# Feed-forward in chunks of tiles, with attention and cross attention of other tiles beside it

**Profile.** One profiled execution on the slowest core, in us unless ns is written; L12 is line 12 of the kernel. 1 busy time (PEld: TensorE's weight loads), 2 busy tenths in 40 slices (PEclk: granted clock), 3 DMA queues, 4 the chain that ended last, 5 costly groups with the idle time before them and its releaser, 6 DMA issues.

```text
span 2032.3 us, 24372 instructions; the slowest of 8 cores (2002.3 to 2032.3 us)
## 1 busy us (share of the span) xinstructions
PE 1870.1 (92%) x8362; PEld 786.6 (39%) x8362; DVE 982.1 (48%) x1414; ACT 614.3 (30%) x912; POOL 109.2 (5%) x203
## 2 busy tenths in 40 slices
PE   5899999999879999999987898987989989999995
PEld 1344544444324444444433232322234434444442
DVE  2342456636634424242455775765764353243346
ACT  3312111113552010101024664653754341101114
POOL 0011100010000000000000000000000000010000
PEclk8999999999979999999998999988999989999998
DMA  9147544372321222222310001003012023233333
GB/s 245 38 61 131 94 98 91 73 98 38 83 104 32 41 38 39 33 45 31 48 32 1 21 1 52 1 9 95 1 32 42 7 35 55 45 52 57 48 48 124
DMA packets 58414, 112.57 MB, mean 55 GB/s; under 512 B 22448, under 2 KB 35248, under 8 KB 55088
## 3 DMA queue, kind: packets, MB, share of 16 engines
q0 software_dynamic: 36720, 65.78, 21.2%
q1 hardware_dynamic: 21568, 45.16, 6.8%
HBM read 163.05 MB, written 13.63 MB: 87 GB/s over the span
## 4 chain that ended last, share of the span: by engine, by line
PE 81%; DVE 8%; ACT 5%; issue 3%; DMA 2%; SPq 1%; DVEq 0%; ACTq 0%; POOLq 0%
PE ps L403 81%; DVE arena L411 6%; ACT arena L407 3%; DVE arena L421 2%; ACT L407 1%; DMA arena<-wo_s 1%; DMA arena<-smallc 1%; ACT arena L427 0%; SPq L220 0%; DMA arena<-wdl 0%; DVEq L204 0%; SPq L435 0%; ACTq L204 0%; DVE arena L429 0%; DVEq L171 0%
## 5 line engine op out<-in xcount | busy, mean ns | idle before, releaser
L403 PE MATMUL ps<-arena 128*128 128x512 bf16 (+3 forms) x8362 | 1870.1, 382 | 150.4 <-DVE arena L411 46.2
L403 PEld LDWEIGHTS ps<-arena 128*128 128x128 bf16 (+1 forms) x8362 | 786.6, 99 | 1233.3 <-issue 418.6
L407 ACT ACTIVATE arena<-ps 128x512 bf16<-128x512 f32 (+5 forms) x500 | 357.7, 724 | 1067.3 <-PE ps L403 999.9
L411 DVE TENSOR_TENSOR arena<-ps,arena 128x512 bf16<-128x512 f32 (+1 forms) x342 | 234.5, 691 | 686.6 <-PE ps L403 618.3
L421 DVE SCALAR_TENSOR_TENSOR arena<-ps,arena 128x512 f32<-128x512 f32 (+1 forms) x445 | 302.4, 691 | 146.2 <-PE ps L403 132.3
L411 DVE TENSOR_TENSOR arena<-arena 128x1024 f32<-128x1024 f32 (+8 forms) x258 | 241.0, 951 | 62.7 <-ACT arena L407 31.7
L421 DVE SCALAR_TENSOR_TENSOR arena<-arena 128x512 bf16<-128x512 f32 (+2 forms) x245 | 166.4, 730 | 80.9 <-ACT arena L407 61.1
L407 ACT ACTIVATE arena<-arena 128x512 bf16<-128x512 f32 (+2 forms) x294 | 166.9, 620 | 121.5 <-DVE arena L421 61.9
L435 POOL DMA_DIRECT2D arena<-wgu x66 | 35.1, 533 | 973.3 <-PE ps L403 952.7
L435 POOL DMA_DIRECT2D arena<-wd x96 | 51.2, 535 | 306.3 <-PE ps L403 302.1
L427 ACT CAST arena<-ps 128x512 bf16<-128x512 f32 x42 | 24.6, 586 | 103.8 <-PE ps L403 103.2
(11 more groups left out here) (16 smaller groups left out, 18.6 us busy)
## 6 DMA issues: line engine op xcount, KB each, us to landing
arena<-wgu POOLq DMA_DIRECT2D x66, 512.0 KB, 5.2
arena<-wd POOLq DMA_DIRECT2D x96, 160.0 KB, 3.2
arena<-x SPq DMA_DIRECT2D x14, 1024.0 KB, 12.3
arena<-wo_s SPq DMA_DIRECT2D x24, 256.0 KB, 2.6
outT<-arena SPq DMA_DIRECT2D x6, 1024.0 KB, 3.9
arena<-w_mkv POOLq DMA_DIRECT2D x8, 512.0 KB, 6.8
tab_s<-arena SPq DMA_DIRECT2D x16, 256.0 KB, 2.2
arena<-tab_s SPq DMA_DIRECT2D x16, 256.0 KB, 2.7
```

What stands on the lines that cost most here:

```text
L403: S.add("pe", lambda e: e.matmul(out, lhsT=lhsT, rhs=rhs, start=start, stop=stop), reads, writes, cost=c)
L407: S.add("act", lambda e: e.activation(out=out, in_=in_, func=func, **kw), reads, writes, cost=0.17 + cols(out) * 0.00085, table=table)
L411: S.add(eng, lambda e: e.tensor_tensor(out=out, in0=in0, in1=in1, op=op), reads, writes, cost=c)
```

**Starting point.**

- time, median of 3 runs (lowest to highest): 2036.63 us (2035.08 to 2037.96)
- the profiled execution's own time: 2034.19 us
- its span on the slowest core, 7: 2032.3 us
- spans of the even cores / of the odd cores: 2002.3 to 2006.5 / 2023.9 to 2032.3 us
- mean granted TensorE clock, core 7: 0.962
- busy, core 7: PE / DVE / ACT / POOL: 1870.1 / 982.1 / 614.3 / 109.2 us
- chain that ended last: PE / DVE / ACT / issue / DMA: 81 / 8 / 5 / 3 / 2 %
- DMA, HBM read and written: 112.57 MB moved; 163.05 MB, 13.63 MB

**Reference program.**

```python
h = h + 0.5 * swiglu(rmsnorm(h, ffn1_norm), ffn1_w_gate, ffn1_w_up, ffn1_w_down)
z = rmsnorm(h, mix_norm) @ w_in
c_q, c_kv, k_rope, z_pool = jnp.split(z, split_pts, axis=-1)
a = mla_group(c_q, c_kv, k_rope, ...)      # 4 heads, causal, softmax, keys 128 + 64 rotary
p = pool_group(z_pool, pool_w, pool_scale) # trailing means over 2, 4, 8, 16 tokens
h = h + jnp.concatenate([a, p], axis=-1) @ w_out
h = h + memory_cross_attention(rmsnorm(h, xattn_norm), rmsnorm(mem, mem_norm), w_mq, w_mkv, w_mo)
h = h + 0.5 * swiglu(rmsnorm(h, ffn2_norm), ffn2_w_gate, ffn2_w_up, ffn2_w_down)
out = rmsnorm(h, final_norm)

def swiglu(x, w_gate, w_up, w_down):
    return (jax.nn.silu(x @ w_gate) * (x @ w_up)) @ w_down

def memory_cross_attention(hn, memn, w_mq, w_mkv, w_mo):   # 4 heads of 256
    q = hn @ w_mq
    k, v = split(memn @ w_mkv)
    return softmax(q @ k.T / 16) @ v @ w_mo
```

**Modification.** The stages become chunks of feed-forward, run one after the other as the main stream: on the odd core first feed-forward of tiles 0 to 2, 3 to 5 and 6 to 7, second feed-forward of tile 5, and of 6 to 7; on the even core 0 to 2 and 3 to 4, twice. Everything else is a side stream: in-projections, attention, output projection and cross attention of one tile after another, and the preparations. In the chunks marked True the SiLU is exp(-x), ln(1 + .), exp(-.), times x, instead of the Silu function. Attention goes head by head, with 512 columns in an exp or an addition instead of 1024. In cross attention w_mq is folded into the keys and w_mo into the values once, kept in HBM and read back in blocks through a ring of buffers, as are w_in's blocks.

```diff
+CHUNKS = {
+    False: [("f1a", 0, (0, 1, 2), False), ("f1b", 0, (3, 4), True), ("f2a", 1, (0, 1, 2), True), ("f2b", 1, (3, 4), False)],
+    True: [("f1a", 0, (0, 1, 2), False), ("f1b", 0, (3, 4, 5), False), ("f1c", 0, (6, 7), True), ("f2a", 1, (5,), True), ("f2b", 1, (6, 7), False)],
+}
...
+    def norms_g(k):
+        tag, which, tiles, _ = chunks[k]
+        for i, t in enumerate(tiles):
+            prev = [c for c in chunks[:k] if len(c[2]) > i]
+            if prev:
+                yield from wait_for(("gu", prev[-1][0], i))
+            yield from wait_for(("xat", t) if which else ("x", t))
...
-            sg = SG[cnt["sg"] % 2]
-            act(sg[0], ps[:, bg, :], AF.Silu, [BPS[bg]], [sg[1]])
-            a = AT[f - f0][i]
-            tt(a[0], ps[:, bu, :], sg[0], ALU.mult, [BPS[bu], sg[1]], [a[1]])
-            pa.put(bg, bu)
+            if viaexp:
+                ex, exb = EX[q]
+                act(ex, ps[:, bg, :], AF.Exp, [BPS[bg]], [exb], scale=-1.0)
+                act(ex, ex, AF.Ln, [exb], [exb], bias=1.0)
+                act(ex, ex, AF.Exp, [exb], [exb], scale=-1.0)
+                tt(ex, ps[:, bg, :], ex, ALU.mult, [BPS[bg], exb], [exb])
+                tt(a, ps[:, bu, :], ex, ALU.mult, [BPS[bu], exb], [ab])
+                pa.put(bg, bu)
+            else:
+                sg, sgb = SG[q]
...
+    def memory_g():
...
+        for h in range(4):
...
+            for kc in range(8):
+                b = yield from pa.get()
+                for d in range(2):
+                    mm(ps[:, b, 0:256], wx[d][0][:, kc * 128:(kc + 1) * 128], KVT[:, 2 * h + d, :], d == 0, d == 1,
+                       [wx[d][1], BKVT[2 * h + d]], [BPS[b]])
...
+                for hf in range(2):
+                    b = yield from pa.get()
+                    for d in range(2):
+                        mm(ps[:, b, :], KVT[:, 8 + 2 * h + d, mb * 128:(mb + 1) * 128], wx[d][0][:, hf * 512:(hf + 1) * 512], d == 0, d == 1,
+                           [wx[d][1], BKVT[8 + 2 * h + d]], [BPS[b]])
...
-            for kb in range(nk + 2):
-                if kb < nk:
-                    hist.append(stage_a(kb))
-                if kb >= 2:
-                    stage_b(*hist[kb - 2])
-                yield 5.0
...
+    LOOK = 3
...
+    def attn_g(t):
+        yield from wait_for(("kv", t), ("q", t))
+        nk = 4 * (t + 1)
+        seq = [(h, kb) for h in range(4) for kb in range(nk)]
...
+            mm(ps[:, b, n0:512], KVN[:, ks], QA[:, h, n0:512], True, False, [BKVN[kb // 4], BQA[h]], [BPS[b]])
+            mm(ps[:, b, n0:512], KR[pr, ks], QPE[pr, h // 2, n0:512], False, True, [BKR[kb // 4], BQPE[h // 2]], [BPS[b]])
+            act(pt[:, n0:512], ps[:, b, n0:512], AF.Exp, [BPS[b]], [ptb], scale=sc_attn)
...
+            mm(ps[:, b, n0:512], CTR[:, kb * 128:(kb + 1) * 128], pt[:, n0:512], kb == 0, kb == nk - 1, [BCTR[kb // 4], ptb], [BPS[b]])
...
+                tt(acc[:, n0:512], acc[:, n0:512], pt[:, n0:512], ALU.add, [accb, ptb], [accb])
...
+        n = len(seq)
+        for i in range(n + LOOK):
+            if i < n:
+                yield from stage_a(i)
+                yield 1.0
+            k = i - LOOK
+            if k >= 0:
+                yield from stage_b(k)
...
-    def xa_q_g(t):
-            for kc in range(8):
-                mm(ps[:, b, :], WMQ[:, kc, c * 128:(c + 1) * 128], HN[i][:, kc, :], kc == 0, kc == 7, [BWMQ, BHN[i][kc]], [BPS[b]])
...
+    def xattn_g(t):
+        yield from wait_for("mem", ("wout", t))
...
+        def scores(k):
+            sl, wt, wb = yield from feed.take()
+            b = yield from pa.get()
             for kc in range(8):
+                mm(ps[:, b, :], wt[:, kc * 128:(kc + 1) * 128], HN[:, kc, :], kc == 0, kc == 7, [wb, BHN[kc]], [BPS[b]])
+            ring.put(sl)
+            act(PX[:, k, :], ps[:, b, :], AF.Exp, [BPS[b]], [BPX[k]], scale=sc_mem)
...
+        for m in range(8):
+            sl, wt, wb = yield from feed.take()
+            b = yield from pa.get()
+            for k in range(8):
+                mm(ps[:, b, :], wt[:, k * 128:(k + 1) * 128], PX[:, k, :], k == 0, k == 7, [wb, BPX[k]], [BPS[b]])
...
+    mix.side(chain(*[norms_g(k) for k in range(len(chunks))]))
+    mix.side(xs())
+    if late:
+        mix.side(chain(*[inproj_g(t) for t in range(8)]))
+        mix.side(chain(*[g(t) for t in own for g in (attn_g, wout_g, xattn_g)]))
     else:
+        mix.side(chain(*[g(t) for t in own for g in (inproj_g, attn_g, wout_g, xattn_g)]))
+    mix.side(tables_g())
+    mix.side(weights_g())
+    mix.side(memory_g())
+    mix.side(chain(*[final_g(i) for i in range(len(own))]))
+    for k in range(len(chunks)):
+        mix.run(ffn_g(k))
     mix.run()
```

More of the change, by code:

```diff
@@ L369, in program @@
         slot_of.update({5: 0, 6: 1, 7: 2})
[L370 to L373, removed]
+    chunks = CHUNKS[late]
     def reg(off, nbytes, dt=F32):
@@ L436, in dma, with take @@
               size=128 * cols(out) * 4 if q == "pool" else 128 * cols(out) * (4 if out.dtype == F32 else 2), done=done)
[L438 to L444, removed]
+    at = [0]
+    def take(nbytes):
+        o = at[0]
+        at[0] += nbytes
+        assert at[0] <= 208 * K
+        return o
@@ L445, in program @@
+    H = [reg(take(16 * K), 16 * K).rearrange("p (c t) -> p c t", c=8) for _ in range(5)]
+    BH = [[sbuf(("H", s, c), s * 16 * K + c * 2 * K, 2 * K) for c in range(8)] for s in range(5)]
+    WQKf, BWQK = tile("wqk", take(2 * K), 2 * K, BF16)
+    WQRf, BWQR = tile("wqr", take(2 * K), 2 * K, BF16)
     WQK = WQKf.rearrange("p (c n) -> p c n", c=2)
     WQR = WQRf.rearrange("p (c n) -> p c n", c=2)
-    POOLWf, BPOOLW = tile("poolw", CB + 4 * K, K, BF16)
+    POOLWf, BPOOLW = tile("poolw", take(K), K, BF16)
@@ L459, in program @@
[L459 to L478, removed]
+    ONES, BONES = tile("ones", take(256), 256, BF16)
@@ new lines, in program @@
+    IDENT, BIDENT = tile("ident", take(256), 256, BF16)
+    TRI, BTRI = tile("tri", take(256), 256, BF16)
+    ONES32, BONES32 = tile("ones32", take(512), 512)
+    SC, BSC = tile("sc", take(NSC * 4), NSC * 4)
+    kvo = [take(n_kv * K) for _ in range(3)]
+    KVN, KR, CTR = [reg(o, n_kv * K, BF16) for o in kvo]
+    BKVN, BKR, BCTR = [[sbuf((nm, t), o + t * K, K) for t in range(n_kv)] for nm, o in zip(("kvn", "kr", "ctr"), kvo)]
+    XNO = take(24 * K)
+    XN = [reg(XNO + 8 * K * i, 8 * K, BF16).rearrange("p (c t) -> p c t", c=8) for i in range(3)]
@@ new lines, in program @@
+    BXN = [[sbuf(("xn", i, c), XNO + (8 * i + c) * K, K) for c in range(8)] for i in range(3)]
+    ATO = take(15 * K)
+    SGO = take(4 * K)
+    SG = [tile(("sg", i), SGO + i * K, K, BF16) for i in range(2)]
+    EX = [tile(("ex", i), SGO + i * 2 * K, 2 * K) for i in range(2)]
+    WGU = [tile(("wgu", i), take(4 * K), 4 * K, BF16) for i in range(3)]
+    WDO = take(4 * K)
+    WD = [tile(("wd", i), WDO + 1280 * i, 1280, BF16) for i in range(3)]
+    WL = [tile(("wl", q), WDO + 2 * K * q, 2 * K, BF16) for q in range(2)]
@@ new lines, in program @@
+    SQ = [tile(("sq", i), take(K), K, BF16) for i in range(3)]
+    RSTD = tile("rstd", take(2 * K), 2 * K)
+    ZHf, _ = tile("zhalo", take(256), 256)
+    ZH = ZHf.rearrange("p (g t) -> p g t", g=4)
+    BZH = [sbuf(("zh", g), at[0] - 256 + g * 64, 64) for g in range(4)]
+    TS16 = tile("ts16", take(64), 64)
+    AW = at[0]
+    o_un = take(8 * K)
+    o_zp = take(4 * K + 128)
+    o_tmp = take(4 * K + 128)
+    o_ct, o_st = take(2 * K), take(2 * K)
+    o_qnt = take(2 * K)
+    NPT = 6 if late else 5
@@ new lines, in program @@
+    UN = reg(o_un, 8 * K, BF16).rearrange("p (c t) -> p c t", c=8)
+    BUN = [sbuf(("un", c), o_un + c * K, K) for c in range(8)]
+    HN = reg(o_hn, 8 * K, BF16).rearrange("p (c t) -> p c t", c=8)
+    BHN = [sbuf(("hn", c), o_hn + c * K, K) for c in range(8)]
+    ZP = [tile(("zp", i), o_zp + 2112 * i, 2112) for i in range(2)]
+    TMP = [tile(("tmp", i), o_tmp + 2112 * i, 2112) for i in range(2)]
+    T12 = [tile(("t12", i), o_tmp + 2 * K * i, 2 * K) for i in range(2)]
+    CT, ST = tile("ct", o_ct, 2 * K), tile("st", o_st, 2 * K)
@@ new lines, in program @@
+    QNT = [tile(("qnt", i), o_qnt + i * K, K, BF16) for i in range(2)]
+    RING = [tile(("blk", i), o_ring + 2 * K * i, 2 * K, BF16) for i in range(NR)]
+    QA = reg(o_qa, 4 * K, BF16).rearrange("p (h t) -> p h t", h=4)
+    BQA = [sbuf(("qa", h), o_qa + h * K, K) for h in range(4)]
+    QPE = reg(o_qpe, 2 * K, BF16).rearrange("p (h t) -> p h t", h=2)
+    BQPE = [sbuf(("qpe", p), o_qpe + p * K, K) for p in range(2)]
+    DY = reg(o_dy, 4 * K, BF16).rearrange("p (g t) -> p g t", g=4)
+    BDY = [sbuf(("dy", g), o_dy + g * K, K) for g in range(4)]
@@ new lines, in program @@
+    PT = [tile(("pt", i), o_pt + i * K, K, BF16) for i in range(NPT)]
+    ACC = [tile(("acc", i), o_acc + 2 * K * i, 2 * K) for i in range(2)]
+    RC = [tile(("rc", i), o_rc + 2 * K * i, 2 * K) for i in range(2)]
```

(215 more changed lines are left out.)

602 lines of the change are left out of this document (175 added, 427 removed).

**Outcome.** About level: a run takes 0.35% more time than it did.

The changed kernel took 2044.05 us (median; 2036.63 before). The ratio is 1.0035 with a 95% interval of 1.0021 to 1.0048: slower by a third of a per cent. Two of its nine executions were in a slow state (2250.48 and 2269.95 us); they count in the median (2042.18 without them), but not in the ratio. The odd cores still set the end (2033.2 to 2042.5 us), and the even cores became a little shorter (1987.8 to 1994.6 us).

A forecast was written before the change was run, and what follows sets the result against it. TensorE on the slowest odd core was taken as the limit: 1870 - 71 (clock) - 7 (fewer matmuls) = 1792 us. Unchanged ends made it 1854; 68 left in the middle and 4 between span and time gave 1926, range 1885 to 1985.

The forecast's parts named there:

- its matmuls are almost the same: TensorE's matmul work: nearly unchanged by the change, 32 fewer in three tiles, 7 us less.
- the 32 full ones fewer that the forecast counted: Cross attention: folded takes 136 matmuls instead of 168 a tile, the folding about 64; 32 fewer in three tiles, 7 us.
- the forecast's 1792: TensorE on the slowest core at full clock without idle time: 1870 - 71 - 7 = 1792 us.
- 71 us from the mean clock: TensorE on core 7: mean granted clock of 0.962 costs about 71 us of 1870.1 busy.
- The 1.29 us that the forecast gave a pair of heads: Attention: 1.29 us of matmuls per pair of heads, beside an exp of 1.02 and an addition of 1.22 us.
- 68 us to remain in the middle: Between the two ends: of 171 us lost there, 40% was expected to remain, 68 us.
- at the ends, for which the forecast had 62: The kernel's two ends: losses stay as they are, 50 us idle and 12 of clock.
- too little feed-forward beside the attention of tiles 6 and 7: Attention of tiles 6 and 7: only one tile of feed-forward beside it, 528 matmuls (113 us) beside some 1440 (310 us).
- The new SiLU hides behind its matmuls: Feed-forward: the new SiLU's three instructions, 0.6 us each, hide behind its 24 matmuls (5.2 us).
- The forecast's own case for a slower time: Mixed chunks: late operands stall TensorE, one-tile chunk awaits weights; nothing won, 30 us added, 2060 us; slower had chance 0.07.

**Why the prediction was wrong.**

The forecast was 1926 us (1885 to 1985), a gain of 5%; the kernel took 2044.05 us, 0.35% longer than before (2036.63).

- **The main cause of the outcome: the change separated the two 64-row matmuls of a pair of heads.** For two heads and a block of keys the kernel before issued latent, latent, rotary, rotary (a latent matmul has 128 rows, a rotary one 64). The two rotary matmuls use different halves of TensorE's rows and started 3 to 4 ns apart, so the second was free. Each entry into 64 rows costs 312 ns instead of 216 from the start before it, and the way out 319. The change goes head by head, so every 64-row matmul stands alone and pays both: 857 ns for a head's three matmuls (312, 319 and 226 for the one behind), 1714 for two heads where the pair took 1292. Over the 168 pairs of an odd core that is 71 us of TensorE time at most. With the rotary part made a plain 128-row matmul (half of its rows zero) in the same order of streams, the kernel after fell from 2044.05 to 1982.68 us, 61 us; with only the pairs taken apart, the kernel before rose from 2037.39 to 2093.63 us, 56 us. Both ways the size agrees.
- The Trainium skill has both halves of this. "TensorE: Matmul & The Clock Gate", Part 3, says that matmuls at different tile positions start about 4 ns apart; the trace agrees with 3 to 4 ns. "TensorEngine Tiling (Array Packing)", Key Properties, says that changing the tiling mode drains TensorE. The trace fits that, with 96 and 103 ns lost on the way in and out and weights that start to load 4 ns before their matmul instead of 214; that the loss is a drain, and not the late weight load itself, no run here shows.
- **The step that failed: "its matmuls are almost the same".** In number they are: 8362 are recorded in both kernels, with 64 full ones replaced by 64 of 256 columns, which is the 32 full ones fewer that the forecast counted. But each was priced at the 0.215 us of a feed-forward stretch, whatever its neighbours. At full clock the matmuls came to about 1862 us (1921.9 busy less 60 of clock) instead of the forecast's 1792: 57 of these 70 us are the 300 full-width rotary matmuls, and 9 are the clock loss of before, which the forecast took as 71 us from the mean clock and which is 62 window by window. The 1.29 us that the forecast gave a pair of heads for six matmuls was right by chance: six at 0.215 is 1.29, and so is a pair with one free matmul and the two switches. The form's own row of before wouldn't have told it either: 61.9 us for 300 is 0.21 each, which looks like the ordinary price. Only the starts of the single matmuls show what a pair saves and a switch costs.
- **A second step was mis-sized: 68 us to remain in the middle.** By the windows, idle time and clock of the slowest core away from the two ends cost 119 us in the kernel after (120.6 idle and 60 of clock, less 61 at the ends, for which the forecast had 62). The reason given, too little feed-forward beside the attention of tiles 6 and 7, is where much of it lies: the 306 us from 1532 us on lost 61 of the 119. (VectorE, 80% busy there by the forecast's estimate, was busy 57.33 and 69.09 us in the first two stretches of 102.) In the kernel with full-row rotary scores no gate, up or down weights were loaded for 247.5 us, and the 204 us from 1532 us on lost 52. With tile 6's second feed-forward as a chunk of its own this stretch lost only 18, but tile 7's attention and cross attention then ended some 100 us later, the lone last tile waited 23 us for its weights, and the time was 1986.66 instead of 1982.68 us. This split moved the loss and didn't remove it.
- **"The new SiLU hides behind its matmuls" was wrong by 12 us.** Its instructions did take about 0.6 us each (though half of 1.02, as the forecast has it, is 0.51). With the Silu function everywhere the kernel took 2031.69 instead of 2044.05 us, despite 137 table loads instead of 43; after the first 102 us TensorE's waits for ScalarE and VectorE fell by 6 to 10 us on each odd core. Which part of the new SiLU makes this wasn't tried apart.
- **Not foreseen at all: 10 us from start addresses.** The constants' 488 bytes moved all later buffers off multiples of 64 bytes; 24 bytes of padding brought 2044.05 to 2034.44 us.
- The forecast's own case for a slower time, late operands stalling the mixed chunks and nothing won in the middle, isn't what happened: idle time fell by 41.6 us. If the three costs simply add (61, 12 and 10; not tried together), the rest of the change won some 75 us of the 110 forecast, and the three costs, 83 us, took all of it; 61 of them are the rotary order.

**What to carry to other kernels.**

When work is reordered, price each matmul form with its neighbours, from the starts of single matmuls and not from its mean: two 64-row matmuls here ran at once (starts 3 to 4 ns apart) when they were adjacent in different halves, and each alone paid a switch in and out (96 and 103 ns). If a new order can't keep them adjacent, fill the rows with zeros and keep the full form; here that cost no more than the pair (0.645 us a head at 0.215 a matmul, against 1.292 for two). And after filling gaps with another stage's work, ask which stretch has none of it left.

**What the runs showed of the hardware.**

- A 128-row matmul of 512 columns takes 215 to 216 ns from start to start with its buffers at multiples of 64 bytes, and 218 to 219 for most of them with the buffers 40 bytes above one; over some 7000 matmuls that is 10 us, and 9.6 us were measured. Whether the weights or the moving operand make it was not tried apart.
- Two 64-row matmuls in opposite halves, back to back, start 3 to 4 ns apart and so take hardly longer than one; but with the switch in and out (96 and 103 ns) the pair of heads takes 1292 ns, no less than six full matmuls would.
- TensorE's granted clock (a mean between its two levels, 1.2 and 2.4 GHz) fell where TensorE had idled: it was 0.83 from 1634 to 1736 us in the kernel with full-row rotary scores, where TensorE was busy 79.07 of 102 us, and 0.98 in the same stretch with the last chunk split, which filled it to 95.44.
